# First loads, the pacing of the last 17 weight loads, and the last store in a 300 MB weight stream

### Which function is being tuned?

```python
h = RMSNorm(x); z = h @ w_in                 # w_in: 2048 x 13,392 (a, b, q, k, v, qi, ki, wi, ga, gb)
c = silu(LayerNorm(conv(a * sigmoid(b)))) @ w_conv_out
a = top_k_attention(q, k, v, qi, ki, wi) @ w_attn_out
x = x + (sigmoid(ga) * c + sigmoid(gb) * a) @ w_out
x = x + (silu(RMSNorm(x) @ w_gate) * (RMSNorm(x) @ w_up)) @ w_down     # D_FF = 5632
y = RMSNorm(x)                               # also returned: k, v, ki, the last rows of the conv input
```

### What does the change do?

The input `x_tail` is loaded in one piece with rows of 6 KB (before: two pieces, rows of 3 KB), `x_rest` in one piece with rows of 10 KB (two pieces of 5 KB), and unit 0 in one piece with rows of 8 KB (two pieces of 4 KB). TensorE does 8 matmuls that nobody reads behind unit 1 and 4 behind unit 3. Each of the last 17 units but the very last is loaded as two halves of its partitions, 64 rows of 8 KB each; a half is issued only when the third half in front of it has landed. At the end the two sums of squares are added in PSUM by two matmuls instead of on VectorE, and the second half of `y` is stored by ScalarE's queue.

```diff
+        IN_STEP = N - 17
+        def landed(n):
+            return 16 * (n // RING_RAW + 1)
+        def wait_landed(engine, n):
+            engine.wait_ge(raw_full[n % RING_RAW], landed(n))
+            if IN_STEP <= n < N - 1:
+                engine.wait_ge(second_rows[n % RING_RAW], 16 * len(range(n, IN_STEP - 1, -RING_RAW)))
...
             def load_unit(n):
                 if n >= RING_RAW:
                     sp.wait_ge(units_used, n - RING_RAW + 1)
-                if n == 0:
-                    for h in range(2):
-                        part = slice(h * UNIT // 2, (h + 1) * UNIT // 2)
-                        sp.dma_start(w_raw[:, 0, part], weights(n)[:, part]).then_inc((raw_full[0], first_half)[h], 16)
+                if n >= IN_STEP:
+                    wait_landed(sp, n - 2)
+                    if n < N - 1:
+                        for h in range(2):
+                            if h:
+                                sp.wait_ge(raw_full[(n - 1) % RING_RAW], landed(n - 1))
+                            sp.dma_start(w_raw[halves[h], n % RING_RAW, :], weights(n)[halves[h]])\
+                                .then_inc((raw_full[n % RING_RAW], second_rows[n % RING_RAW])[h], 16)
                 elif n < N - 1:
                     sp.dma_start(w_raw[:, n % RING_RAW, 0:width(n)], weights(n)).then_inc(raw_full[n % RING_RAW], 16)
-                else:
+                if n == N - 1:
                     for c in range(4):
...
-            def load_rest(j):
-                sp.dma_start(x_rest[:, 8 * j:8 * j + 8, :], a["x_rest"][j]).then_inc(x_rest_in[j], 16)
+            def load_rest(_):
+                sp.dma_start(x_rest[:], a["x_rest"]).then_inc(x_rest_in, 16)
...
-            for j in range(2):
-                sp.dma_start(x_tail[:, 8 * j:8 * j + 8, :], a["x_tail"][j]).then_inc(x_in[j], 16)
+            sp.dma_start(x_tail[:], a["x_tail"]).then_inc(x_in, 16)
             queued[1].append(("load_rest", 0))
-            queued[2].append(("load_rest", 1))
...
-            for j in range(2):
-                sp.wait_ge(y_ready[j], 1)
-                sp.dma_start(o["y"][:, j, :], h2[:, j, :]).then_inc(y_out, 16)
+            sp.wait_ge(y_ready[0], 1)
+            sp.dma_start(o["y"][:, 0, :], h2[:, 0, :]).then_inc(y_out, 16)
...
+            def final_squares():
+                wait_free(("ssq", 1))
+                for c in range(2):
+                    pe.wait_ge(y_squared, c + 1)
+                    done = mm(PT[:, 0:1], fold[:], y_ssq[:, c:c + 1], start=c == 0, stop=c == 1)
+                done.then_inc(ssq_summed, 1)
...
+            def keep_warm(count):
+                for _ in range(count):
+                    mm(H[0][:, 0:P], ones[:], ident[:], start=True, stop=True)
+            keep_warm(16)
             for n in range(N):
                 unit(n)
+                if n in (1, 3):
+                    keep_warm(8 if n == 1 else 4)
...
-            summed_squares(1, y_squared)
+            final_squares()
...
             fn(h2[:, 1, :], h2[:, 1, :], ACT.Copy, scale=rstd[:, 0:1]).then_inc(y_ready[1], 1)
+            sc.wait_ge(y_ready[1], 1)
+            sc.dma_start(o["y"][:, 1, :], h2[:, 1, :]).then_inc(y_out, 16)
...
-            token_rstd(1, y_scaled)
+            dve.wait_ge(ssq_summed, 2)
+            v.tensor_scalar(var[:, 0:1], PT[:, 0:1], 1.0 / D, EPS, ALU.mult, ALU.add).then_inc(var_taken, 1)
+            dve.wait_ge(y_scaled, 1)
+            newton_column(rstd[:, 0:1], std[:, 0:1], var[:, 0:1], tmp[:, 0:1])
```

More of the change, by code:

```diff
@@ L64, in build @@
     ALU, ACT = mybir.AluOpType, mybir.ActivationFunctionType
-    D = a["x_tail"].shape[0] * a["x_tail"].shape[2] * P
+    D = a["x_tail"].shape[1] * P
     KEYS = TAIL + REST
@@ L314, in build @@
         smax, snmax, ssum, srec = (sb(n, [P, 2]) for n in ("smax", "snmax", "ssum", "srec"))
-        ssq = sb("ssq", [P, 2])
+        ssq, y_ssq = sb("ssq", [P, 2]), sb("y_ssq", [P, 2])
         bias = sb("bias", [P, SK])
@@ L407, in build @@
         hi_ready, lo_ready, units_used = sem("hi_ready"), sem("lo_ready"), sem("units_used")
-        x_in, x_rest_in = [sem("x_in0"), sem("x_in1")], [sem("x_rest_in0"), sem("x_rest_in1")]
+        x_in, x_rest_in = sem("x_in"), sem("x_rest_in")
         vecs_in, conv_in, ki_in, bias_in, late_in, final_in = (
@@ L440, in build @@
                              "rstd_ready"))
-        gain_spread, gain_copied, first_half = sem("gain_spread"), sem("gain_copied"), sem("first_half")
+        gain_spread, gain_copied = sem("gain_spread"), sem("gain_copied")
+        second_rows = [sem(f"second_rows{s}") for s in range(RING_RAW)]
         last_quarter = [sem(f"last_quarter{c}") for c in range(1, 4)]
@@ L608, in unit @@
                 else:
-                    pe.wait_ge(raw_full[n % RING_RAW], 16 * (n // RING_RAW + 1))
+                    wait_landed(pe, n)
                 if name == "k":
@@ L659, in unit @@
                     for j in range(2):
-                        if n == 0 and j:
-                            pe.wait_ge(first_half, 16)
                         for h in range(2):
@@ L845, in _ @@
                      "o_T": o_T, "m": m_, "x1": x1_, "g_final": g_final_, "act": hidden}
-            for _ in range(16):
-                mm(H[0][:, 0:P], ones[:], ident[:], start=True, stop=True)
+            def keep_warm(count):
+                for _ in range(count):
+                    mm(H[0][:, 0:P], ones[:], ident[:], start=True, stop=True)
+            keep_warm(16)
             for n in range(N):
                 unit(n)
+                if n in (1, 3):
+                    keep_warm(8 if n == 1 else 4)
                 for step, arg in after[n]:
@@ L881, in _ @@
             for j in range(2):
-                sc.wait_ge(x_in[j], 16)
+                sc.wait_ge(x_in, 16)
                 fn(sq_tail[:, 8 * j:8 * j + 8, :], x_tail[:, 8 * j:8 * j + 8, :], ACT.Square).then_inc(x_squared, 1)
@@ L885, in _ @@
             for j in range(2):
-                sc.wait_ge(x_rest_in[j], 16)
+                sc.wait_ge(x_rest_in, 16)
                 fn(sq_rest[:, 8 * j:8 * j + 8, :], x_rest[:, 8 * j:8 * j + 8, :], ACT.Square).then_inc(x_squared, 1)
@@ L1026, in y_ @@
                     sc.wait_ge(y_squared, 1)
-                fn(squares[:], B[j][:], ACT.Square, accum_out=ssq[:, j:j + 1]).then_inc(y_squared, 1)
+                fn(squares[:], B[j][:], ACT.Square, accum_out=y_ssq[:, j:j + 1]).then_inc(y_squared, 1)
             steps = {"rstd": rstd_, "ki": ki, "ki_T": ki_T, "qi": qi, "q": q, "ga": gate_a, "gb": gate_b, "idx": idx,
@@ L1094, in _ @@
             for j in range(2):
-                dve.wait_ge(x_in[j], 16)
+                dve.wait_ge(x_in, 16)
                 scaled(j, h_tail, x_tail)
@@ L1468 @@
         slots = [xp[s * T:(s + 1) * T] if prompt and s >= 0 else np.zeros_like(mine) for s in range(c - before, c)]
-        x_keys = np.concatenate(slots + [mine], axis=0).T.reshape(2, D // P // 2, P, keys).transpose(0, 2, 1, 3)
+        x_keys = np.concatenate(slots + [mine], axis=0).T.reshape(D // P, P, keys).transpose(1, 0, 2)
         own["x_tail"], own["x_rest"] = arr(x_keys[..., keys - TAIL:]), arr(x_keys[..., :keys - TAIL])
```

### Where does the old version spend its time?

One profiled execution on the slowest core, in us unless ns is written; L12 is line 12 of the kernel. 1 busy time (PEld: TensorE's weight loads), 2 busy tenths in 40 slices (PEclk: granted clock), 3 DMA queues, 4 the chain that ended last, 5 costly groups with the idle time before them and its releaser, 6 DMA issues.

```text
span 895.4 us, 8620 instructions; the slowest of 8 cores (892.0 to 895.4 us)
## 1 busy us (share of the span) xinstructions
PE 720.0 (80%) x3673; PEld 328.9 (37%) x3673; DVE 211.1 (24%) x333; ACT 126.2 (14%) x154; POOL 26.1 (3%) x32
## 2 busy tenths in 40 slices
PE   6799999999999999999997567676666666666665
PEld 3364554565667556655322111121111111111311
DVE  3552456777332323431201000000000000000001
ACT  2310313123233223620001000000000000000001
POOL 3001100000000100000000000000000000000000
PEclk9999999999999999999989999999999999999999
DMA  8999999999999999999999999999999999999995
GB/s 272 341 335 341 333 339 340 333 341 340 331 355 345 346 340 332 354 332 340 333 347 342 335 339 343 347 338 336 343 344 341 339 339 343 340 340 337 345 339 185
DMA packets 45989, 299.58 MB, mean 335 GB/s; under 512 B 7553, under 2 KB 7682, under 8 KB 10880
## 3 DMA queue, kind: packets, MB, share of 16 engines
q1 hardware_dynamic: 44286, 294.55, 96.5%
q0 software_dynamic: 1376, 4.45, 1.5%
q10 hardware_dynamic: 290, 0.04, 0.0%
HBM read 297.31 MB, written 1.71 MB: 334 GB/s over the span
## 4 chain that ended last, share of the span: by engine, by line
PE 48%; DMA 47%; DVE 1%; issue 1%; SPq 1%; ACT 0%; DVEq 0%
PE A L663 15%; DMA w_raw<-in_w_up 13%; DMA w_raw<-in_w_gate 13%; DMA w_raw<-in_w_down 13%; PE B L663 4%; PE H L637 4%; PE H L627 4%; PE H L639 3%; PE H L638 3%; PE H L629 3%; PE H L628 3%; DMA w_raw<-in_w_down_last 3%; DMA w_raw<-in_w_conv 3%; DMA w_raw<-in_w_o 3%; PE H L687 2%; PE A L687 2%
## 5 line engine op out<-in xcount | busy, mean ns | idle before, releaser
L687 PE MATMUL H<-w_raw,h_own 128*64 128x512 f32 x640 | 156.0, 609 | 87.0 <-DMA w_raw<-in_w_up 45.2
L663 PE MATMUL A<-w_raw,h_tail 128*64 128x512 f32 x512 | 123.1, 611 | 11.9 <-DMA w_raw<-in_w_conv 11.1
L687 PEld LDWEIGHTS H<-w_raw,h_own 128*64 128x64 f32 x640 | 39.3, 137 | 202.2 <-DMA w_raw<-in_w_up 80.2
L663 PE MATMUL B<-w_raw,act 128*64 128x512 f32 x320 | 77.3, 604 | 41.2 <-DMA w_raw<-in_w_down 41.0
L1056 DVE TENSOR_TENSOR w_lo<-w_raw,w_hi 128x2048 fp32r<-128x2048 f32 (+1 forms) x33 | 74.8, 2268 | 91.4 <-ACT w_hi L865 84.0
L1352 DVE SCALAR_TENSOR_TENSOR hid<-H,rstd,silu_t 128x512 f32<-128x512 f32 (+1 forms) x6 | 4.2, 706 | 329.7 <-PE H L687 287.7
L865 ACT ACTIVATE w_hi<-w_raw 128x2048 fp32r<-128x2048 f32 (+1 forms) x33 | 62.4, 1890 | 113.3 <-DMA w_raw<-in_w_k 60.5
L627 PE MATMUL H<-h_hi,w_hi 128*128 128x256 f32 x256 | 73.7, 288 | 0.9 <-issue 0.9
L628 PE MATMUL H<-h_lo,w_hi 128*128 128x256 f32 x256 | 72.0, 281 | 0.0
L629 PE MATMUL H<-h_hi,w_lo 128*128 128x256 f32 x256 | 72.0, 281 | 0.0
L663 PEld LDWEIGHTS A<-w_raw,h_tail 128*64 128x64 f32 x512 | 32.9, 137 | 76.1 <-issue 57.6
(11 more groups left out here) (248 smaller groups left out, 493.7 us busy)
## 6 DMA issues: line engine op xcount, KB each, us to landing
w_raw<-in_w_gate SPq DMA_DIRECT2D x40, 1024.0 KB, 28.6
w_raw<-in_w_up SPq DMA_DIRECT2D x40, 1024.0 KB, 29.0
w_raw<-in_w_down SPq DMA_DIRECT2D x40, 1024.0 KB, 29.0
w_raw<-in_w_k SPq DMA_DIRECT2D x16, 1024.0 KB, 20.0
w_raw<-in_w_v SPq DMA_DIRECT2D x16, 1024.0 KB, 18.3
w_raw<-in_w_q SPq DMA_DIRECT2D x16, 1024.0 KB, 17.5
w_raw<-in_w_ga SPq DMA_DIRECT2D x16, 1024.0 KB, 17.2
w_raw<-in_w_gb SPq DMA_DIRECT2D x16, 1024.0 KB, 13.8
```

Source lines behind the costliest of these rows:

```text
L663: done = mm(out[j][halves[h], :], own, raw[:, quarter(2 * j + h)], start=start and name != "down", stop=stop and name != "down")
L687: done = mm(out[halves[h], :], own[:, 2 * u + kk, :], raw[:, quarter(2 * kk + h)], start=start and kk == 0, stop=stop and kk == 1)
```

### What were the times without the change?

| what | value |
|---|---|
| median of 3 runs | 900.24 us (900.18 to 924.4) |
| the profiled execution: its time, its span on the slowest core | 897.39 us, 895.4 us |
| spans of the 8 cores | 892.0 to 895.4 us |
| busy share of TensorE, VectorE, ScalarE | 80%, 24%, 14% |
| bytes moved by DMA, mean rate over the span | 299.58 MB, 335 GB/s |
| rate in the stretch 600 to 800 us, DMA share there | 341 GB/s, 1.00 |
| rate in the first fortieth of the span (22 us) and in the last | 272 GB/s, 185 GB/s |
| the chain that ended last, by engine | TensorE 48%, DMA 47%, all else 5% |

### What was predicted before the run?

The prediction took the DMA stream of weights, at 341 GB/s, to bound the kernel. Gains of 1.0 (start), 1.2 (end of stream) and 0.5 us (chain behind the last load) summed to 2.7 us, giving 897.5 us, range 892.5 to 904.

### Did it help?

Run time went up by 3.2%.

The changed kernel takes 931.28 us (median), the kernel before, timed beside it, 901.55 us: ratio 1.0317, 95% interval 1.0294 to 1.034, so some 29 us slower. Each median is over all four runs of its kernel, one of them a slow one, and the ratio over the fast runs alone, so it is a little under 931.28 / 901.55. The forecast was 897.5 us with a range of 892.5 to 904.

A forecast was written before the change was run, and what follows sets the result against it.

The forecast's parts named there:

- Issuing in step holds the leading engines back: End of the stream: pacing the last 17 units lets the lagging engine meet less traffic, gaining 1.2 us of 3.6 lost.
- the 3.68 us of matmuls at the end of the kernel before: End of the kernel: matmuls counted as the first part of the chain behind the last load, 3.68 us.
- The strongest way to the other side: Paced halves: store latency must hide behind two halves, 3.1 us; drifting engines starve, 0.3 us each, about 908 us.
- Start 1.0 us from longer rows: Start, 5.4 to 9 us: slices at mean 210 GB/s lose 1.4 us; rows twice as long give back about 1.0.
- end 0.5 us from a shorter chain and a second store queue: Behind the last load: one VectorE step (0.17 us) goes and the second store no longer queues, about 0.5 us gained.
- The extra matmuls: Start: the added matmuls fall where TensorE waits for loads, and cost nothing.
- The bound: Whole kernel: the weight stream keeps DMA fully busy at 341 GB/s in the middle; only the two ends can give.

### Why was the prediction wrong?

**The main cause, which the prediction did not have.** The change splits each of the last units into the lower and the upper 64 partitions and lets three such halves be in flight. Into 64 neighbouring partitions, paced like this, the 16 DMA engines together move 222 GB/s, where loads into all partitions ran at 341; for the 16 units that are split, 16.8 MB, that is 76 us instead of 49, 26 of the some 29 us that the kernel lost (ratio 1.0317, 1.0294 to 1.034). With every second partition in place of neighbouring ones, all else equal, the paced stretch runs at 283 GB/s and the ratio is 1.0124; with only the partitions written changed and the source left as it was, 271 GB/s and 1.0114. So it is the partitions written, not the rows read nor the 64 rows. The Trainium skill states the rule on the page "SBUF — State Buffer", section "Door 1: The DMA port swizzle": a range of 64 neighbouring partitions reaches 8 of the 16 ports, with a limit of about 218 GB/s, and no more ports than a range of 32. The trace agrees, a little above the page's figure: 222 GB/s in the paced stretch, and 227 on the slowest core when the same halves are issued without waits.

**"Issuing in step holds the leading engines back; I count 1.2 us gained."** This is the step that failed, in sign and in size: pacing the last 17 units by halves cost some 29 us. The prediction took 341 GB/s for the halves as for whole units (1.54 us for 512 KB); measured are 512 KB / 222 GB/s = 2.4 us. The pacing as an idea was read rightly in one point, that part of the loss at the end only moves to where the pacing sets in: with every second partition and six halves in front the stream ends without a trickle, but a hole of 1.9 us stands at its start, and the kernel takes 0.9986 of the time before (0.9973 to 0.9998), as without any pacing (0.9985, 0.9975 to 0.9995). No gain of the pacing can be measured. One row was also read loosely: the 3.68 us of matmuls at the end of the kernel before are those of the last two units, and not all of them stand behind the last load. They begin at 885.20 us, while bytes still come until 887.4; only 1.5 us of matmuls are left by then.

**The strongest way to the other side: latency that two halves cannot hide, if the engines drift apart, 0.3 us for each, about 908 us.** That three halves in flight are too few is so, and is the second cause. With halves of the columns, which reach all 128 partitions, and three of them in flight a half took 5.4 us to land, where 1.573 MB at 341 GB/s would take 4.6 us; DMA share 0.89, 287 GB/s, ratio 1.0127. Halves of every second partition gave 283 GB/s with three in flight; with six a half landed in 9.2 us, which is 3.146 MB at 342 GB/s, and the loss was gone. At 283 GB/s the 16.8 MB take 59 us instead of 49, about 0.3 us for each of 32 halves, the size that was named. That size was worked out from no row, so its fit is luck, and whether the engines drift apart, the condition that was named with it, no view shows. Its time was left outside the range, and in the changed kernel it is for the most part covered: the engines, slowed by the target, were busy at a share of 1.02. The two costs do not add up: the halves without any waits lost 27.5 us in one run, the waits with halves of every second partition 11 us, both together 29.

**Start 1.0 us from longer rows, end 0.5 us from a shorter chain and a second store queue.** Without halves and pacing the kernel gained 1.3 us (0.4 to 2.2), against 1.5 forecast. The sum fits, but its two terms are not borne out, so the fit is at least in part luck. Start: on the slowest core 6.91 MB came in the first 24 us of that run, 6.63 MB before, and the 0.28 MB are 0.8 us at 341 GB/s; over the 8 cores, however, the mean is 6.71 MB (6.55 to 6.91) against 6.65 (6.55 to 6.75), 0.2 us, and in the changed kernel 6.65. So the 1.0 us is not shown. The extra matmuls ran in front of waits of 2.6 and 1.6 us for the next load on the slowest core of that run, as forecast. End: the VectorE step went and the chain to the scaling was 0.2 us shorter, but the store that ScalarE issued landed after 2.7 us (2.1 before). From the squares of the second half to the end of the span the 8 cores took 6.43 us (median), before 6.56, so 0.1 us and not 0.5. Where the rest of the 1.3 us comes from is open.

**The bound.** That DMA bounds the kernel and only the two ends can give anything is not contradicted for gains: the largest that was measured is 1.3 us (0.4 to 2.2). A loss had no such limit: 6% of the bytes at two thirds of the rate cost 3% of the time.

### What carries over to other kernels?

When a load is split to pace it, split so that each piece still reaches partitions all over the memory: halves of the columns or every second partition, not the lower and the upper 64. Choose the depth of a pacing by measuring the rate at more than one depth, not from the latency of one small store: here 1.5 MB in flight gave 271 to 287 GB/s and 3 MB gave 342, and depths between were not tried. The time to landing does not tell the depth by itself, as it grows with it (5.4 us with three halves, 9.2 with six). And before a stream is paced, look at where its loss will go: here it only moved from the end of the stream to the point where the pacing set in.

### What did the runs show that was not expected?

- A DMA share of 1.0 says nothing of the rate: 1.02 at 222 GB/s, 0.99 at 338 GB/s. A packet counts as busy for as long as it takes, however slow, so idle share and GB/s must be read side by side.
- With neighbouring halves and no waits the cores of one execution went apart, from 227 to 324 GB/s between 850 and 880 us at the same DMA share, with spans from 904.4 to 921.4 us. That waiting for earlier halves keeps the engines on the same half, and so takes this way out from them, is inferred from the rates.
- The slow loads also reached TensorE: with waits of up to 3.3 us for a unit its mean granted clock was 0.78 from 850 to 880 us (1.00 before), so that it was at 1.2 instead of 2.4 GHz for part of the stretch. The 16 matmuls of the last two units took 5.12 us instead of 3.68, 1.4 us of the loss; the granted clock was 0.68 from 917 to 924 us, around them, and 1.00 from 885 to 889 us before.
